# Building the next network's input forms during a mixer's output projections, on one core

**Profile.** How to read it: one execution, slowest core, us unless ns; L and a number is a source line. 1 busy time by engine, 2 the same in 40 slices (tenths; PEclk the granted TensorE clock), 3 DMA queues, 4 the chain that set the end, 5 groups by cost and what they waited for, 6 DMA issues and landing times.

```text
span 2605.3 us, 35440 instructions
## 1 busy us (share of the span) xinstructions
PE 2496.2 (96%) x13644; PEld 2415.1 (93%) x13644; DVE 1657.6 (64%) x2900; ACT 1046.5 (40%) x2015; POOL 90.9 (3%) x101
## 2 busy tenths in 40 slices
PE   4999999999999899999999999999999699999997
PEld 4999999999449899999999999999998699999996
DVE  7756665752544757574677656665754875767574
ACT  6433343431553534243455433343443542434241
POOL 0000000014000000000000000000002200000000
PEclk9999999999889999999999999999999799999998
DMA  2212111121001111211111112111121112212121
GB/s 101 73 65 73 65 66 64 69 95 60 17 1 49 49 57 65 73 65 65 65 65 55 68 65 73 65 65 65 69 75 37 67 53 70 72 66 81 65 69 63
DMA packets 28247, 166.29 MB, mean 64 GB/s; under 512 B 3376, under 2 KB 3632, under 8 KB 15536
## 3 DMA queue, kind: packets, MB, share of 16 engines
q1 hardware_dynamic: 26496, 160.64, 17.7%
q10 hardware_dynamic: 1584, 3.38, 0.3%
HBM read 160.73 MB, written 3.28 MB: 63 GB/s over the span
## 4 chain that ended last, share of the span: by engine, by line
PE 71%; issue 22%; DVE 4%; ACT 2%; POOL 1%; DMA 0%; POOLq 0%; ACTq 0%; DVEq 0%
PE banks L1361 26%; PE banks L1438 13%; PE banks L1440 13%; PE banks L1439 13%; PE banks L1491 2%; PE banks L1526 1%; PE banks L1505 1%; PE banks L1354 1%; DVE xf_lo L972 1%; ACT xf L615 0%; DVE xf_lo L985 0%; POOL w_sum L516 0%; POOL w_sum L518 0%; PE banks L1400 0%; ACT xf_hi L626 0%
## 5 line engine op out<-in xcount | busy, mean ns | idle before, releaser
L1438 PE MATMUL banks<-xf_hi,w_hi 128*128 128x400 f32 (+2 forms) x2464 | 848.7, 344 | 70.3 <-DVE xf_lo L985 23.4
L1439 PE MATMUL banks<-xf_lo,w_hi 128*128 128x400 f32 (+2 forms) x2464 | 848.7, 344 | 0.0
L1440 PE MATMUL banks<-xf_hi,w_lo 128*128 128x400 f32 (+2 forms) x2464 | 846.1, 343 | 0.0
L1438 PEld LDWEIGHTS banks<-xf_hi,w_hi 128*128 128x128 f32 x2464 | 466.3, 189 | 73.6 <-issue 51.7
L1440 PEld LDWEIGHTS banks<-xf_hi,w_lo 128*128 128x128 f32 x2464 | 468.5, 190 | 0.0
L1439 PEld LDWEIGHTS banks<-xf_lo,w_hi 128*128 128x128 f32 x2464 | 466.7, 189 | 0.4
L566 ACT ACTIVATE w_hi<-raw 128x512 fp32r<-128x512 f32 (+3 forms) x564 | 310.4, 559 | 373.5 <-PE banks L1361 365.6
L1361 PE MATMUL banks<-act_hi,w_lo 128*128 128x400 f32 (+2 forms) x1408 | 366.4, 341 | 0.0
L1361 PE MATMUL banks<-act_lo,w_hi 128*128 128x400 f32 (+2 forms) x1408 | 366.2, 341 | 0.0
L1361 PE MATMUL banks<-act_hi,w_hi 128*128 128x400 f32 (+2 forms) x1408 | 365.7, 341 | 0.0
L566 ACT ACTIVATE w_hi<-w_sum 128x512 fp32r<-128x512 f32 x368 | 230.3, 630 | 332.7 <-DVE w_sum L895 128.6
(11 more groups left out here) (162 smaller groups left out, 2453.1 us busy)
## 6 DMA issues: line engine op xcount, KB each, us to landing
raw<-gate_up_dram SPq DMA_DIRECT2D x88, 1024.0 KB, 4.8
raw<-down_dram SPq DMA_DIRECT2D x32, 768.0 KB, 4.2
raw<-down_dram SPq DMA_DIRECT2D x32, 640.0 KB, 3.9
raw<-w_in_dram SPq DMA_DIRECT2D x5, 1024.0 KB, 4.8
raw<-w_fourier_dram SPq DMA_DIRECT2D x8, 576.0 KB, 3.8
raw<-w_out_dram SPq DMA_DIRECT2D x4, 1024.0 KB, 4.8
h<-x_dram ACTq DMA_DIRECT2D x8, 400.0 KB, 9.0
y_dram<-h SPq DMA_DIRECT2D x8, 400.0 KB, 2.5
```

The lines of the kernel that those rows point to most:

```text
L1438: M.matmul(out, a_hi, b_hi, start=fresh and k == 0, stop=False, skip_group_check=True)
L1439: M.matmul(out, a_hi, b_lo, start=False, stop=False, skip_group_check=True)
L1440: ins = M.matmul(out, a_lo, b_hi, start=False, stop=k == KP - 1, skip_group_check=True)
```

**Starting point.**

- median of 3 runs: 2608.82 us (2608.74 to 2614.94)
- profiled execution: 2607.15 us, span 2605.3 us
- TensorE busy: 2496.2 us, 96% of the span
- VectorE busy: 1657.6 us, 64%
- ScalarE busy: 1046.5 us, 40%
- GpSimd busy: 90.9 us, 3%
- mean granted TensorE clock: 0.978
- chain of work that ended last: TensorE 71%, issue 22%, VectorE 4%, ScalarE 2%
- DMA: 166.29 MB, mean 64 GB/s

**Reference program.**

```python
h = concat(meta, x)
for layer in (0, 1):
    h = h + 0.5 * swiglu(rms_norm(h), w_gate, w_up, w_down)      # 1024 -> 2816 -> 1024
    hn = rms_norm(h)
    if layer == 0:   # [q|k|v|pool] = hn @ w_in; 8 heads of 64, 2 kv heads, keys within 128
        h = h + concat(window_attention(q, k, v, sink), multiscale_pool(u)) @ w_out
    else:            # 4 groups of 256 channels: Re(2-D DFT over positions and channels)
        h = h + fourier(hn) @ w_out_fourier
    h = h + 0.5 * swiglu(rms_norm(h), w_gate2, w_up2, w_down2)
return rms_norm(h)[:, 16:]
def swiglu(x, w_gate, w_up, w_down):
    return (silu(x @ w_gate) * (x @ w_up)) @ w_down
```

**Modification.** The tensors that share memory are laid out anew. The mixers' outputs (`mx_hi`, `mx_lo`; `pd0` to `pd3`, `px`) lie in the memory of the FFN activations, and in parts of the forms that are made late, so that most forms' memory is free during the output projections; the sums of squares of an FFN's norm lie in the end of the memory of the forms' low parts, those of the others in the gate's. The output projections use PSUM banks 4 to 7 instead of 0 to 3. Parts are made pair by pair in every network, B11 and T1 of a pair behind its even tile, T2 and B22 behind the odd one, T3 and B21 with the next pair or during j = 0. N4 (in the last network B21 as well) is kept at the place of its high part, and its parts are made during j = 0 in calls of two k; its high part then lies where the low parts lie, and TensorE swaps the two. The statistics come after the fourth product of j = 0 (before: the second), the broadcast after the seventh (before: the fifth). The second T1 operand (the gained second half) is kept in T3's place in place of a buffer `b12`. Weight units ahead of a first hidden tile are made between the forms.

```diff
...
 WEIGHT_OF = ("A11", "S1", "S2", "S4", "S3", "A12", "A22")
 FORM_OF = ("B11", "T1", "T2", "B22", "T3", "B21", "N4")
-FORM_AT = {"N4": 0, "B11": 1, "T1": 2, "T2": 3, "B22": 4, "T3": 5, "B21": 6}
+FORM_AT = {name: n for n, name in enumerate(FORM_OF)}
 QUARTER = KP * P
...
 FULL_AT = [16 * (n // 2 + 1) for n in range(N_LOADS)]
-LATE = (1, 3)
+LATE = (("N4",), ("N4",), ("N4",), ("B21", "N4"))
+TAIL = ("T3", "B21", "N4")
 ADD_AT, HI_AT, LO_AT = {}, {}, {}
+def plan_forms(f):
+    def hi(name, k):
+        HI_AT[f, name, k] = len(set(HI_AT.values())) + 1
+    def lo(name, k):
+        LO_AT[f, name, k] = len(set(LO_AT.values())) + 1
+    def tail(k):
+        for name in TAIL:
+            if name not in LATE[f]:
+                hi(name, k)
+                lo(name, k)
+    for k in range(KP):
+        for name in ("T1", "T2", "N4", "T3"):
+            ADD_AT[f, name, k] = len(ADD_AT) + 1
+        hi("B11", k)
+        hi("T1", k)
+        lo("B11", k)
+        if k:
+            tail(k - 1)
+        hi("T2", k)
+        hi("B22", k)
+        for name in ("T1", "T2", "B22"):
+            lo(name, k)
+    tail(KP - 1)
+    for name in LATE[f]:
+        for k in range(0, KP, 2):
+            hi(name, k)
+            lo(name, k)
+            HI_AT[f, name, k + 1] = HI_AT[f, name, k]
+            LO_AT[f, name, k + 1] = LO_AT[f, name, k]
 for _f in range(N_FFN):
-    if _f in LATE:
-        for _k in range(KP):
-            for _x in ("T1", "T2", "T3"):
-                ADD_AT[_f, _x, _k] = len(set(ADD_AT.values())) + 1
-        _n = len(set(ADD_AT.values())) + 1
-        for _k in range(KP):
-            ADD_AT[_f, "N4", _k] = _n
-        for _x in FORM_OF:
-            _n = len(set(HI_AT.values())) + 1
-            for _k in range(KP):
-                HI_AT[_f, _x, _k] = LO_AT[_f, _x, _k] = _n
-    else:
-        for _k in range(KP):
-            for _x in ("T1", "T2", "T3", "N4"):
-                ADD_AT[_f, _x, _k] = len(set(ADD_AT.values())) + 1
-            for _x in FORM_OF:
-                HI_AT[_f, _x, _k] = LO_AT[_f, _x, _k] = len(set(HI_AT.values())) + 1
+    plan_forms(_f)
...
+    (_, square_x, sum_sq_x) = scope([
+        ("before_sq", [P, WL + 2 * XF - 2 * T], f32), ("square_x", [P, T], f32), ("sum_sq_x", [P, T], f32)])
+    diag = acth32[:, 4, :]
+    projected = 6 * T + 4 * POOL_W
+    (_, xn_hi, xn_lo, q_sb, k_sb, v_sb, u_pad, _, mx_hi, mx_lo) = scope([
+        ("w_lo_m", [P, WL], f32),
         ("xn_hi", [P, KD, T], f32r), ("xn_lo", [P, KD, T], f32r),
         ("q_sb", [P, 4, T], f32), ("k_sb", [P, T], f32), ("v_sb", [P, T], f32),
-        ("v_tok", [P, len(ATT_TILES), P], f32), ("u_pad", [P, 4, POOL_W], f32),
+        ("u_pad", [P, 4, POOL_W], f32), ("fill_m", [P, 2 * XF - 2 * KD * T - projected], f32),
+        ("mx_hi", [P, KD, T], f32r), ("mx_lo", [P, KD, T], f32r)])
...
+         ("cs_hi", [P, CS], f32r), ("cs_lo", [P, CS], f32r),
+         ("pd0_hi", [P, 2, NF], f32r), ("pd0_lo", [P, 2, NF], f32r),
+         ("pd1_hi", [P, 2, NF], f32r), ("pd1_lo", [P, 2, NF], f32r),
+         ("pd2_hi", [P, 2, NF], f32r), ("pd2_lo", [P, 2, NF], f32r),
+         ("px_hi", [P, NF], f32r), ("px_lo", [P, NF], f32r)])
+    (_, pd3_hi, pd3_lo, _, odd, _, dft_hi, dft_lo) = scope([
+        ("before_pd3", [P, WL + 2 * XF - KP * TH - 4 * NF], f32),
+        ("pd3_hi", [P, 2, NF], f32r), ("pd3_lo", [P, 2, NF], f32r),
+        ("fill_odd", [P, KP * TH], f32), ("odd", [P, NF], f32),
+        ("fill_dft", [P, 2 * AC + 4 * T - NF - DFT], f32),
         ("dft_hi", [P, 2, DCOL], f32r), ("dft_lo", [P, 2, DCOL], f32r)])
+    pd_hi_of, pd_lo_of = (pd0_hi, pd1_hi, pd2_hi, pd3_hi), (pd0_lo, pd1_lo, pd2_lo, pd3_lo)
...
+    def sums_of(i):
+        return (square_x, sum_sq_x) if NORMS[i] in NORM_FFN else (square_g, sum_sq_g)
+    def plain_of(i):
+        return (xn_hi, xn_lo) if i == NORMS.index("mix_0") else (fx_hi, fx_lo)
+    def form32(f, name):
+        return xfh32 if name in LATE[f] else xf32
...
         def gained_tile(f, m):
             i, k = NORMS.index(("ffn1_0", "ffn2_0", "ffn1_1", "ffn2_1")[f]), m // 2
-            if m % 2 == 0 and k:
-                act.wait_ge(form_added, ADD_AT[f, "T3", k - 1])
             for half, c, t, n in token_parts(f):
-                if m % 2:
-                    out = xf32[:, FORM_AT["B22" if half else "B21"], k, c:c + n]
-                elif half:
-                    out = b12[:, c:c + n]
-                else:
-                    out = xf32[:, FORM_AT["B11"], k, c:c + n]
-                last = A.activation(out, h[:, m, t:t + n], ACT.Copy,
+                name = (("B11", "T3"), ("B21", "B22"))[m % 2][half]
+                last = A.activation(form32(f, name)[:, FORM_AT[name], k, c:c + n], h[:, m, t:t + n], ACT.Copy,
                                     scale=gain[:, i * KD + m:i * KD + m + 1])
             last.then_inc(gained, 1)
...
-        def form_high_all(f, form):
-            C = FFN_COLS[f]
-            if form[0] == "B":
-                act.wait_ge(gained, (f + 1) * KD)
+        def form_tail(f, k):
+            for form in TAIL:
+                if form not in LATE[f]:
+                    form_high(f, form, k)
+        def form_late(f, form):
+            C, at = FFN_COLS[f], FORM_AT[form]
+            act.wait_ge(form_added, ADD_AT[f, "N4", KP - 1])
+            if form == "N4":
+                act.wait_ge(stat_done, NORMS.index(("ffn1_0", "ffn2_0", "ffn1_1", "ffn2_1")[f]) + 1)
             else:
-                act.wait_ge(form_added, ADD_AT[f, form, KP - 1])
-            A.activation(xf_hi[:, FORM_AT[form], :, 0:C], xf32[:, FORM_AT[form], :, 0:C], ACT.Copy)\
-                .then_inc(form_hi, 1)
+                act.wait_ge(unit_done, GU[f][0])
+            for k in range(0, KP, 2):
+                A.activation(xf_lo[:, at, k:k + 2, 0:C], xfh32[:, at, k:k + 2, 0:C], ACT.Copy)\
+                    .then_inc(form_hi, 1)
         def norm_tile(i, m, next_unit=None):
             if NORMS[i] in NORM_FFN:
                 f, k = NORM_FFN[NORMS[i]], m // 2
+                gained_tile(f, m)
                 if m % 2 == 0:
-                    squares(i, m)
-                    gained_tile(f, m)
                     form_high(f, "B11", k)
-                else:
-                    gained_tile(f, m)
                     form_high(f, "T1", k)
                     squares(i, m)
-                    for form in ("T2", "B22", "T3", "B21", "N4"):
-                        form_high(f, form, k)
-                        if next_unit is not None and form in ("T2", "T3"):
-                            next_unit += 1
-                            weights_to(next_unit)
+                    if k:
+                        form_tail(f, k - 1)
+                else:
+                    form_high(f, "T2", k)
+                    if next_unit is not None:
+                        weights_to(next_unit)
+                    form_high(f, "B22", k)
+                    squares(i, m)
             else:
                 if i != norm_of("final"):
                     plain_hi(i, m)
...
                     act.wait_ge(unit_done, n0 + 1)
                     if J >= 2:
                         act.wait_ge(prod_done, J - 1)
+                    A.activation(g[:, 0:C], banks[:, acc, 0:C], ACT.Copy).then_inc(copied, 1)
                     if j == 0:
-                        act.wait_ge(sum_done, 7 * (norm_of(("ffn1_0", "ffn2_0", "ffn1_1", "ffn2_1")[f]) + 1))
-                    A.activation(g[:, 0:C], banks[:, acc, 0:C], ACT.Copy).then_inc(copied, 1)
+                        form_tail(f, KP - 1)
                     if not first:
                         act.wait_ge(scaled, SCALED_AT[J - 1])
                         A.activation(gate[1 - j % 2][:, 0:W], gate[1 - j % 2][:, 0:W], ACT.Silu)\
...
                     act.wait_ge(unit_done, n0 + 2)
                     if J:
                         act.wait_ge(up2_done, J)
-                    if j == 0:
-                        act.wait_ge(form_added, ADD_AT[f, "N4", KP - 1])
                     A.activation(p5[:, 0:C], banks[:, SUM53, 0:C], ACT.Copy).then_inc(copied, 1)
+                    if j == 0 and "B21" in LATE[f]:
+                        form_late(f, "B21")
                     weights_to(n0 + 2)
                     act.wait_ge(unit_done, n0 + 3)
...
                         A.activation(act_hi[:, t - 1, 0:W], act32[:, t - 1, 0:W], ACT.Copy)\
                             .then_inc(act_hi_done, 1)
                     weights_to(n0 + 3)
+                    if j == 0:
+                        form_late(f, "N4")
                     weights_to(n0 + 4)
                     act.wait_ge(unit_done, n0 + 5)
                     if J:
                         act.wait_ge(prod_done, J)
-                    if j == 0:
-                        act.wait_ge(bcast_done, BCAST_NORMS.index(
-                            norm_of(("ffn1_0", "ffn2_0", "ffn1_1", "ffn2_1")[f])) + 1)
```

(164 more changed lines are left out.)

77 lines of the change are left out of this document (38 added, 39 removed).

**Effect.** Run time stayed within half a per cent, down by 0.41%.

| | before | after |
|---|---|---|
| median | 2608.82 us (2606.29 to 2614.94, 9 runs) | 2598.27 us (2596.06 to 2605.92, 9 runs) |
| ratio | | 0.9959, 95% interval 0.9946 to 0.9973 |
| profiled span | 2605.3 us | 2594.9 us |
| VectorE busy | 1657.6 us | 1661.7 us |
| ScalarE busy | 1046.5 us | 1053.0 us |

A forecast was written before the change was run, and what follows sets the result against it. TensorE, busy 96% of the span, sets the time; idle handovers can be won. About 11 us (even mixer), 13 (Fourier mixer), 3 (second network) and perhaps 1 (first) sum to 28, taken as 26: 2583 us, between 2573 and 2597.

The forecast's parts named there:

- the stop behind the even mixer: Handover from even mixer to next FFN: 8.0 and 3.4 us waits, 3 us slow clock, less new waits; about 11 us won.
- less 4 us in the projections: Fourier mixer's output projections: six more VectorE passes of about 0.5 us per pair of tiles, charged 4 us of loss.
- The Fourier half: After the Fourier mixer: 15.4 and 3.3 us waits and 3 us clock, less 5 and 4 us; about 13 us won.
- the tail behind the Fourier mixer: After the Fourier mixer: 5 us lost to a tail through ScalarE, GpSimd and VectorE that 4.4 us of matmuls don't cover.
- 3 us at the third network: Network the prediction calls second: begun urgent forms first, wins some 3 us of waits in the 19.3 us group.
- 1 us at the first: First network: paced by the arriving activations, wins perhaps 1 us, less what late N4 costs.
- The rival: Projections and first hidden tiles: form work saturates VectorE, weight parts come late, all gain lost, 2618 us; chance of slower 0.02.

**Why the prediction was wrong.**

**The outcome in one sentence.** The change made the kernel 10.5 us faster (2608.82 to 2598.27) because it removed the stop behind the even mixer, worth 13.3 us in the profiled execution; what was won behind the Fourier mixer was paid back in that mixer's own output projections, whose loop over the channel tiles (from GpSimd's first to its last add of the odd product into `h`, called the stretch here) grew from 49.7 to 62.4 us.

**Right: the stop behind the even mixer goes away.** The prediction counted 8.0 and 3.4 us of waits and 3 us of slow clock, less 2 to 3 us for new waits, as about 11 us. It was 13.3 us: from the end of the even projections to the first down projection of the next network the old kernel took 94.1 us, and the changed one and six variants with the same even half 80.8 to 80.9. In the changed kernel TensorE waited only 1.2 us in the handover, for a weight part, and the granted clock was 1.00 from 850 to 900 us, where it had averaged 0.90 (0.50, which is 1.2 GHz, from 856.5 to 859.9, right after the wait of 8.0 us). The even projections themselves took 69.84 us before and 69.83 after; VectorE was busy for only 29.8 of 70 us there, and the new passes fit.

**Wrong, and the main step that failed: "less 4 us in the projections" of the Fourier mixer.** The prediction put six more VectorE passes of half a microsecond on each pair of tiles, which is 12 us for the four pairs, and charged 4, because VectorE was busy for only 57.7 of 86 us. It took the rest to fit into idle time. The stretch grew by 12.8 us. The share over 86 us hid the loop: the window takes in 33 us ahead of the first odd add, in which VectorE was busy for only 10.8. Over four tiles of the loop itself (from VectorE's last add of the second tile to that of the sixth) the old kernel had VectorE busy for 27.1 of 29.2 us, so there was no room. The change adds twelve passes to four tiles, about 0.47 us apart, so 5.6 us; VectorE's busy time rose by 7.4 us and its idle time by 1.8, and 29.2 us became 38.4. With the last network's forms alone put back behind the projections, the stretch was 52.6 us, TensorE's wait for the forms 15.2 us, and the kernel took 2596.86 us, which can't be told from the 2598.27 with them moved. The Fourier half brought nothing, where 13 us had been forecast.

**What holds that loop.** Three things together, and no one of them alone. The first is the added passes, 5.6 of the 9.2 us by which four tiles grew. The second is a ring of steps that wait for each other: ScalarE copies the odd product, GpSimd adds it and folds weights, and ScalarE copies the folded weights and this tile's forms before the next odd product. The third is what the prediction had no term for: GpSimd and VectorE hold each other up, and the profile counts that as busy. Easing the first two one at a time brought little. Cutting ScalarE's high copies to 8 columns left the stretch at 62.5 us; cutting VectorE's low subtractions to 4 columns left 60.6; copying the odd product earlier left the kernel at 2597.64 us. In that last kernel a VectorE pass of 384 columns takes 0.54 us alone and 1.63 us while GpSimd runs. With the odd product copied earlier and GpSimd's weight folds cut to 4 columns as well, the same VectorE passes were busy for 27.7 us in four tiles and not 37.7, and the kernel took 2587.71 us. That this is close to the forecast of 2583 is in part luck. Such waiting was in the old loop before the change: summed over four tiles, the passes took 7.7 us more than the shortest of their shape in the old kernel, 9.4 in the changed one and 2.0 with the folds cut (an estimate from the timelines). So this waiting had already taken about a quarter of VectorE's time (7.7 of 29.2 us), the change added 1.7 us to it, and cutting the folds relieves a part that the old kernel had too. The old kernel with its folds cut was not run, so how much the change would gain without that waiting stays open. The Trainium skill, in "SBUF — State Buffer", section "Who interferes with whom", says that a VectorE instruction with two inputs in SBUF contends with a GpSimd instruction that reads SBUF, and that the one that comes second waits until the first is done. The traces agree: with the odd copy first and the subtractions cut, a pass of 4 columns took 1.27 us beside GpSimd and 0.15 us otherwise, while in the changed kernel VectorE's adds that take one input from PSUM kept their 0.42 us beside GpSimd's fold at 2010.09.

**Wrong in size: the tail behind the Fourier mixer.** The prediction took 15.4 and 3.3 us of waits off and put 5 us of tail on, for forms that P1 and P5, the next network's first two products, don't cover. TensorE waited 2.4 and 5.1 us there, for weight parts and not for forms: VectorE makes them in program order behind the last tiles' adds, and P5's weight came at 2056.4. Over the whole stage (1960 to 2090 us) TensorE's waits only went from 28.7 us to 26.1, as its waits for weight parts in the projections grew from 10.0 to 17.6 us.

**Wrong: 3 us at the third network, 1 us at the first.** These are the two networks whose forms were made tile by tile before as well; the prediction calls the third one the second. The gains became a loss of 0.5 and of 1.2 us. Making the urgent forms first did not help at the third: P5 wants T1's low part of the last pair, which overwrites T1 in place and so comes behind T2's sum, which needs the last tile. VectorE reached that tile's add at 1388.80, although TensorE had begun the next network at 1383.23, and TensorE then waited 4.7 us, until 1392.11, as the low part ended at 1392.06, and 0.9 us for a weight part. Before it had waited 1.1 and 3.6 us. At the first network the changed kernel has one new wait for a weight part, of 1.25 us at 45.5.

**The rival.** The prediction's strongest way to the other side was VectorE filling up so that weight parts come late. It priced this at 2618 us, all of the gain given back. Its mechanism happened, in one of the two mixers and not in both, and it gave back 13 us.

**What to carry to other kernels.**

Before moving work into a loop, take the busy time of its helper engines over a few whole turns of that loop; a window that also holds what comes before makes a full engine look free. Where VectorE and GpSimd run in one loop, part of VectorE's busy time is waiting: compare the durations of passes of one shape (1.38 and 0.29 us for 135 columns in the old kernel), and count GpSimd's work against VectorE's room. And a handover that is shortened needs its next weights as early as its next activations, or the wait only changes its name.

**What the runs showed of the hardware.**

When ScalarE copied the next tile's odd product ahead of this tile's forms, VectorE lost its 3.9 us of idle time in four tiles, and the same passes took 3.2 us longer (34.5 to 37.7 us busy), so the loop went at nearly the same pace (37.7 us for 38.4). Cost under contention does not follow size: a pass of 4 columns beside GpSimd took 1.27 us, more than the 0.99 us of a pass of 800 columns that met nothing. GpSimd pays as well: its folds took 1.28 us alone and 1.59 us beside VectorE's passes.
